# Second-layer memory weights and shared key/value weights loaded during the last two experts, gathered rows in another buffer

### What is the reference?

```python
mem_kv = jnp.einsum('bmd,ldf->lbmf', mem_prompt, w_mem_kv)      # both layers
...
for l in range(DEPTH):
    if l >= N_A_LAYERS and shared is None:
        kv = x @ p['w_kv_shared']                               # x: after layer 0, MoE included
    ...
    x = layernorm(DN_ALPHA * x + mix, p['ln1_g'][l], p['ln1_b'][l])
    ffn = grouped_moe(x, ...)   # y = sum_e gate[:, e] * (silu(t @ w_gate[e]) * (t @ w_up[e])) @ w_down[e]
    x = layernorm(DN_ALPHA * x + ffn, p['ln2_g'][l], p['ln2_b'][l])
```

### Which lines change?

The two tensors of the memory projection and its features go to the buffer `gu_one` (that of experts 1, 4, 7, 10, 13) and are loaded one expert earlier. `w_kv_shared` goes to the same places as before, but its first piece is loaded after the down projection of expert 13 and the other two after the gate and up of expert 14. `back` moves to the start of the ring (the buffers of expert 15's gate and up weights). The loads of `w_in_b` now wait for the layer norm of all three tiles, those of the cached keys and values come ahead of them, and ScalarE's wait for the same layer norm ahead of some copies is gone.

```diff
--- before.py
+++ after.py
@@ -216,7 +216,7 @@
         zm = Region(Z + 3 * D)
         gu_one_at = zm.at
         gu_one = zm.cut(2 * SLOT).rearrange("p (u k f) -> p u k f", u=2, k=KC)
-        back = Region(gu_one_at).cut(2, 3, D)
+        back = Region(0).cut(2, 3, D)
 
         xs_at = zm.at
         x_rows = zm.cut(XGW // P, D)
@@ -376,9 +376,10 @@
         WARM = ([128] * 6, [0] * 6)
         T_LAG, O_LAG = 2, 3
 
-        w_mem = [ring[i][:, :].rearrange("p (k f) -> p k f", k=KC) for i in (0, 2)]
-        mem_in1 = ring[3][:, 0:2 * D].rearrange("p (t d) -> p t d", t=2)
-        mem_feat1 = ring[3][:, 2 * D:4 * D].rearrange("p (k m) -> p k m", k=KC)
+        one = Region(gu_one_at)
+        w_mem = [v[:, :].rearrange("p (k f) -> p k f", k=KC) for v in (ring[0], one.cut(SLOT))]
+        mem_in1 = one.cut(2, D)
+        mem_feat1 = one.cut(KC, MEM)
         w_ina = [ring[2 + i][:, 0:4 * A_IN].rearrange("p (k f) -> p k f", k=4) for i in range(2)]
         w_uq = ring[4][:, 0:3 * AH * QKD].rearrange("p (k f) -> p k f", k=3)
         w_q = arena[:, 0:3 * AH * P].rearrange("p (k h f) -> p k h f", k=3, h=AH)
@@ -501,6 +502,10 @@
                 src = ins["expert_w_down"][l].rearrange("e (h p c) n -> e p h c n", h=2, c=2)
                 for h in range(2):
                     sp.dma_start(dn[j][:, h], src[bass.ds(e, 1), :, h].rearrange("o p c n -> (o p) c n")).then_inc(s, 16)
+
+            def load_kvs(c):
+                kvs = ins["w_kv_shared"].rearrange("(p k) f -> p k f", k=KC)
+                sp.dma_start(w_kvs[c], kvs[:, :, 512 * c:512 * (c + 1)]).then_inc(w_in[f"kvs{c}"], 16)
 
             def experts(l, before_gu0, before_down, before_gu1):
 
@@ -525,9 +530,14 @@
                         sp.wait_ge(down_done, NE * l + e + 1)
                         load_down(l, e + 3, e % 3, dn_in[e % 3])
                 if l == 0:
-                    sp.wait_ge(up_done, NE - 1)
+                    sp.wait_ge(up_done, NE - 2)
                     sp.dma_start(mem_in1, ins["mem_prompt"][0].rearrange("(t p) d -> p t d", p=P)).then_inc(mem_in_s, 16)
                     load_mem(1)
+                    sp.wait_ge(down_done, NE - 2)
+                    load_kvs(0)
+                    sp.wait_ge(up_done, NE - 1)
+                    for c in (1, 2):
+                        load_kvs(c)
                 sp.wait_ge(starts_ready, l + 1)
                 more = sp.value_load(flag[0:1, 0:1], min_val=0, max_val=1)
                 sp.wait_ge(up_done, NE * (l + 1))
@@ -541,26 +551,16 @@
                         load_down(l, e, 0, ov[l]["ov_w"])
                     sp.wait_ge(ov[l]["ov_y"], (PASSES - 1) * NE)
 
-            def load_kvs(c):
-                kvs = ins["w_kv_shared"].rearrange("(p k) f -> p k f", k=KC)
-                sp.dma_start(w_kvs[c], kvs[:, :, 512 * c:512 * (c + 1)]).then_inc(w_in[f"kvs{c}"], 16)
-
             half_loads("out0", ins["w_out"][0], "qm")
             experts(0, "kq2", "kq2", "outs0")
             sp.wait_ge(down_done, NE)
-            for t in range(3):
-                sp.wait_ge(back_in[t], 32)
-            load_kvs(0)
+            sp.dma_start(k_past, ins["cache_diff_k"][0].rearrange("(t p) h m d -> p t (h m d)", p=P)).then_inc(diff_in, 16)
             sp.wait_ge(proj_ready, job_end("memkv1"))
-            for c in (1, 2):
-                load_kvs(c)
+            sp.dma_start(v_all[:, 2:4, :], ins["cache_diff_v"][0].rearrange("(t p) h d -> p t (h d)", p=P)).then_inc(diff_in, 16)
+            sp.wait_ge(ln_done, 6)
             inb = ins["w_in_b"][0].rearrange("(p k) f -> p k f", k=KC)
             for i in range(2):
                 sp.dma_start(w_inb[i], inb[:, 4 * i:4 * i + 4, :]).then_inc(w_in["inb"], 16)
-
-            sp.dma_start(k_past, ins["cache_diff_k"][0].rearrange("(t p) h m d -> p t (h m d)", p=P)).then_inc(diff_in, 16)
-            sp.wait_ge(ln_done, 6)
-            sp.dma_start(v_all[:, 2:4, :], ins["cache_diff_v"][0].rearrange("(t p) h d -> p t (h d)", p=P)).then_inc(diff_in, 16)
             sp.wait_ge(*emptied(job_end("memkv1") - 1))
             store_mem(1, mem_raw1[:, 0], mem_v1)
             for dst, src in ((mem_raw1[:, 1], ins["cache_mem_k"][1, 0]), (smem_v1, ins["cache_mem_v"][1, 0])):
@@ -1300,8 +1300,6 @@
             def new_kv(t):
                 for c, b in jobs(f"kvs{t}"):
                     moves = kvs_moves(t, c, b)
-                    if c:
-                        ac.wait_ge(ln_done, 6)
                     for d, s in moves[:-1]:
                         own(nc.scalar.copy(d, s))
                     out_of(nc.scalar.copy(*moves[-1]))
```

### What does the profiler show before the change?

How to read it: one execution, slowest core, us unless ns; L and a number is a source line. 1 busy time by engine, 2 the same in 40 slices (tenths; PEclk the granted TensorE clock), 3 DMA queues, 4 the chain that set the end, 5 groups by cost and what they waited for, 6 DMA issues and landing times.

```text
span 974.3 us, 9957 instructions
## 1 busy us (share of the span) xinstructions
PE 807.6 (83%) x3956; PEld 401.4 (41%) x3956; DVE 331.4 (34%) x731; ACT 184.0 (19%) x446; POOL 44.0 (5%) x58
## 2 busy tenths in 40 slices
PE   6989999988799978787699789889887998878650
PEld 4666777453333322222344666644433332222210
DVE  1025454263422221222531343436442322122128
ACT  1213334010221111110200144600103211111010
POOL 1021000002000000000200000000110000000010
PEclk9988999979989999999989897989798999889885
DMA  9633009465989999999693600571589999999943
GB/s 358 202 113 132 1 1 370 192 259 201 409 331 425 426 425 428 421 429 395 213 405 97 246 2 1 230 332 71 245 296 381 374 428 424 428 423 428 422 151 107
DMA packets 43872, 273.30 MB, mean 281 GB/s; under 512 B 6424, under 2 KB 11230, under 8 KB 26160
## 3 DMA queue, kind: packets, MB, share of 16 engines
q1 hardware_dynamic: 32032, 243.66, 61.0%
q0 software_dynamic: 5888, 19.95, 6.2%
q10 hardware_dynamic: 5904, 9.04, 2.7%
HBM read 253.88 MB, written 18.73 MB: 280 GB/s over the span
## 4 chain that ended last, share of the span: by engine, by line
PE 52%; DMA 25%; DVE 11%; SPq 6%; ACT 3%; issue 2%; ACTq 1%; POOL 1%; DVEq 0%; POOLq 0%
DMA arena<-in_expert_w_up 22%; PE bank L883 16%; PE bank L831 6%; PE bank L897 5%; PE bank L1117 5%; PE bank L814 3%; SPq L472 2%; PE bank L750 2%; PE bank L802 2%; PE bank L795 1%; PE bank L906 1%; PE bank L728 1%; PE bank L1082 1%; DMA arena<-expert_rows,out_row 1%; PE bank L647 1%
## 5 line engine op out<-in xcount | busy, mean ns | idle before, releaser
L883 PE MATMUL bank<-arena 128*64 128x512 f32 x1024 | 248.7, 644 | 57.2 <-DMA arena<-in_expert_w_up 42.2
L883 PEld LDWEIGHTS bank<-arena 128*64 128x64 f32 x1024 | 79.1, 148 | 223.7 <-issue 169.2
L897 PE MATMUL bank<-arena 128*64 128x512 f32 x512 | 116.9, 598 | 16.6 <-DVE arena L1745 16.6
L1745 DVE COPY arena<-bank 128x256 f32<-128x256 f32 x32 | 13.6, 424 | 274.1 <-PE bank L890 274.1
L897 PEld LDWEIGHTS bank<-arena 128*64 128x64 f32 x512 | 33.9, 136 | 77.5 <-issue 54.8
L1311 ACT ACTIVATE arena<-bank 128x256 f32<-128x256 f32 x32 | 12.3, 384 | 274.1 <-PE bank L883 274.1
L831 PE MATMUL bank<-arena 128*128 128x512 f32 x128 | 57.1, 608 | 1.3 <-ACT arena L1173 1.3
L1753 DVE RECIPROCAL arena<-arena 128x256 f32<-128x256 f32 x32 | 56.1, 1753 | 1.1
L1117 PE MATMUL bank<-arena 128*128 128x512 f32 x96 | 44.4, 625 | 5.4 <-DMA arena<-in_w_kv_shared 4.6
L814 PE MATMUL bank<-arena 128*128 128x288 f32 x128 | 38.8, 464 | 4.1 <-DVE arena L1851 4.1
L1333 ACT COPY arena<-bank 128x512 f32<-128x512 f32 x32 | 18.8, 587 | 105.7 <-PE bank L897 105.7
(11 more groups left out here) (249 smaller groups left out, 882.1 us busy)
## 6 DMA issues: line engine op xcount, KB each, us to landing
arena<-in_expert_w_gate SPq DMA_DIRECT2D x32, 2048.0 KB, 19.2
arena<-in_expert_w_up SPq DMA_DIRECT2D x32, 2048.0 KB, 23.9
arena<-in_expert_w_down SPq DMA_DIRECT2D x64, 1024.0 KB, 26.3
arena<-in_w_out SPq DMA_DIRECT2D x4, 2048.0 KB, 9.8
expert_rows<-arena ACTq DMA_DIRECT2D x64, 128.0 KB, 7.6
arena<-in_w_kv_shared SPq DMA_DIRECT2D x3, 2048.0 KB, 10.7
arena<-in_w_mem_kv SPq DMA_DIRECT2D x2, 2048.0 KB, 20.6
arena<-sorted_rows POOLq DMA_DIRECT2D x2, 2048.0 KB, 9.1
```

What stands on the lines that cost most here:

```text
L883: last = mm(bank[j][64 * half:64 * half + 64, :].rearrange("p (u f) -> p u f", u=2), slots[:, k, 0:CAP], w[:, :, k, 256 * half:256 * half ...
L897: last = mm(bank[3 + j][64 * n:64 * n + 64, :], hid_t[:, j, c, 64 * half:64 * half + 64], w[:, half, c, 512 * n:512 * n + 512], start=(hal ...
```

### How fast was the old version?

| what | value |
|---|---|
| median of 3 runs | 978.5 us (975.52 to 980.4) |
| profiled execution, its own time | 976.06 us |
| its span in the trace | 974.3 us |
| TensorE matmul busy | 807.6 us (83%) |
| VectorE busy | 331.4 us (34%) |
| ScalarE busy | 184.0 us (19%) |
| GpSimd busy | 44.0 us (5%) |
| data moved by DMA | 273.30 MB, mean 281 GB/s |
| mean granted TensorE clock | 0.918 of full |

### What was predicted before the run?

The prediction took a chain from the last expert's store through gathers to the shared projection as the bound. Its terms, -0.3 + 4.7 + 2 to 4 + 1 less a regain, gave about +6.5 us: 984.5 us, range 977.5 to 991.

### What happened to the run time?

The kernel now needs 0.63% more time.

| | median | lowest to highest | runs |
|---|---|---|---|
| before | 978.22 us | 967.78 to 983.92 | 22 |
| after | 983.12 us | 974.98 to 989.97 | 22 |

The ratio is 1.0063 with a 95% interval of 1.0039 to 1.0087: the changed kernel is slower, by 0.0063 x 978.2 = 6.2 us (3.8 to 8.5). The ratio is that of the fast runs and not the quotient of the two medians, which differ by 4.9 us. Its profiled execution was its quickest one (974.98 us, span 973.2 us), and its first 454 us, where little is changed, went by 5.3 us sooner than in the trace of before. So the two spans can't be compared as a whole; the stretch that the change touches can. I measure it from the start of the last expert's last group of down matmuls (L897) to the first matmul of the shared projection (L1117).

The account below looks back on a forecast made before the run.

Parts of the forecast that it names:

- That the load was not what the shared projection waited for: Ahead of the shared projection: VectorE's copy ends at 486.93, matmuls start at 487.19, so early weights give back about 0.25 us.
- The store: 4.7 us later: Store of the last expert's rows: lands in 7.0 us under the weight stream against 2.3 us in quiet queues.
- The stream's end at about 478 us: DMA engines: 6 MB more behind the expert weights, full to about 463 us, keep them busy another 15 us.
- The gathers: 2 to 4 us more: Gathers of the expert rows, 5.6 us each: estimated 2 to 4 us more under the rest of the stream.
- The chain from the combine to the projection keeps its 13 us: From tile 0's combine to the shared matmuls: the chain of some 13 us keeps its length.
- A microsecond of clock: TensorE ahead of the shared matmuls: idles longer, which may cost it a microsecond of clock.
- The memory weights: no gain: Memory projection: loading its weights earlier gains nothing; its matmuls start at 467.78 behind a copy and end at 481.75.
- The regain of about 2 us: Gathers: later ones no longer wait, which takes something off the summed loss, leaving about +6.5 us.

### Why was the prediction right, and which of its steps missed?

The forecast was 984.5 us, slower; measured was 983.12 us, a ratio of 1.0063 (1.0039 to 1.0087) to before. What held the passage and what the early weights would delay was right. The size of the store's delay, the end of the stream, a microsecond of clock and a regain of 2 us were not.

**The main cause.** The 6 MB of shared key/value weights, asked for during the last two experts, fill the DMA engines just when the last expert's rows are stored and all tokens' rows are gathered, and the start of the shared projection hangs on both. The store took 2.40 us before and 5.45 with the change, the second gather of tile 0 5.7 and 8.8 us up to the combine. With those weights asked for only after the gathers, and the rest of the change kept, the kernel took 975.21 us (ratio 0.9989, 0.9955 to 1.0024), and the stretch from the last down matmuls to the shared projection was 27.9 us, against 28.2 before and 34.2 with the change.

**That the load was not what the shared projection waited for.** The forecast read the 4.57 us which the trace put down to the load as hardly anything to gain (0.25 us), since VectorE's copy of the transposed tile ended only 0.26 us before the matmuls began. Right (the copy ended at 486.93, the matmuls began at 487.19): with the weights there early, TensorE waited 4.08 us for that copy. The kernel before with the first 2 MB piece alone asked for early even took 982.45 us, ratio 1.0044.

**The store: 4.7 us later.** Right in kind, too large in size: it rose from 2.40 to 5.45 us, by 3.05 us. The 7.0 us that the forecast used was the median over the stores beside the experts' weights, from issue to landing, and the 2.3 us that of the last two. Timed the same way, the last two took 5.3 us with the change. Why these lost less than the stores between the experts stays open; another kernel, with 2 MB asked for early, has 5.41 us for the same step.

**The stream's end at about 478 us.** Missed. That was in the time of the trace before, 14 us after the last store began (463.85). With the change the store began at 458.53, and the last piece of the shared weights, issued at 453.3, landed 28.1 us later, at 481.4, which is 23 us after it. The forecast counted 15 us for the 6 MB alone; in that time the DMA engines carried the store and the gathers as well, and the stream lay beside all of tile 0's gathers.

**The gathers: 2 to 4 us more.** Right, as an estimate without a row behind it: 5.7 us from the issue of tile 0's second gather to its combine became 8.8, which is 3.1 us. With the weights asked for between the last store and the gathers, the store took 2.40 us, the gathers 9.29 us, and the kernel 980.57 us (ratio 1.0043). With 2 MB asked for early in the kernel before, it was the reverse, 5.41 and 5.25 us. The two delays are separate: 3.5 us and 2.4 us of stretch alone, 6.0 together, each from one trace.

On how such transfers share the engines, the Trainium skill, DMA: Bandwidth & Descriptors, section "Queues, rings and completion order", says that each engine goes round between the queue rows that have work, a packet at a time. The trace agrees as far as it shows this: the store, on ScalarE's queue, landed in 5.45 us although SyncE's queue still held shared weights that took 28.1 us or more from issue to landing. It was slowed and not put behind them.

**The chain from the combine to the projection keeps its 13 us.** Right: 487.19 - 474.05 = 13.1 us before, 487.87 - 474.88 = 13.0 after, so nothing of the delay was regained on it. In it the transposes of tile 0 end 3.6 us before VectorE's copy of them begins (481.59 + 1.04 = 482.63 and 486.25), and 3.3 us after the change (483.79 and 487.08), since VectorE combines and normalizes tile 1 in between. So the last wait ahead of the projection comes from this order of VectorE's work; no run tried another.

**A microsecond of clock.** Not seen in the time. With the change TensorE stood idle longer ahead of tile 0's shared matmuls (5.53 us before the transposes, which followed directly in the trace of before), and the mean granted clock of the stretch fell from 0.98 to 0.90 of 2.4 GHz. The 8 transposes took 1.97 us in place of 1.04 (granted clock 0.50 from 482 to 487 us, the lower level of 1.2 GHz), but they ended 3.3 us before the copy, off the path. And the 48 matmuls behind took 22.52 us and not 23.57. In the three trial kernels (all weights after the gathers, after the last store, the first piece alone early) they took 23.80, 23.73 and 22.58 us, with no order by idle time. The 2.1 us which the changed kernel's trace regained up to the first scores of the second layer's differential attention (552.03 - 487.87 = 64.2 against 553.44 - 487.19 = 66.3) are of this kind: 1.05 us of them lie in these 48 matmuls and 1.03 in 16 later ones (6.84 and 5.81 us). Whether they belong to the change stays open; the whole kernels can't settle it, as they lost 6.2 us by the ratio (3.8 to 8.5) and 4.9 by the medians, with 6.0 in the stretch.

**The memory weights: no gain.** Right: asked for 15.4 us sooner (420.74 against 436.16), they landed at about the same point, 420.74 + 36.8 = 457.5, which is 3.9 us after the start of the last down matmuls, against 436.16 + 26.8 = 463.0, which is 4.0 us after it. In both kernels they are asked for after all expert weights of the layer, and those kept the queue busy, so an earlier issue only waited longer.

**The regain of about 2 us.** Not there. The forecast's terms add up to -0.3 + 4.7 + 3 + 1 = 8.4 us with the gathers at their middle, and it took that down to 6.5 us for what later gathers would regain. Nothing was regained (the chain of 13 us kept its length). (On the 978.5 us of before this makes 985.0, and 984.5 was forecast.) The stretch came out 6.0 us longer: the store had been taken 1.65 us and the clock 1 us too large, and the regain took off 1.9 us that never came back. These errors nearly cancel; that the total came so near is partly luck.

### What carries over to other kernels?

Before weights are asked for earlier, look at what else wants the DMA engines in that time: small transfers on the critical chain (a store, then gathers of its rows) ran in 2.4 and 5.3 us here on quiet engines and in 5.4 and 9 us beside a stream. A wait that no buffer needs may be there to keep such a stream behind the chain; here, taking it away cost 0.6%. And a wait put down to a load is worth only what lies between it and the second-last thing that the engine needed, here a copy that ended 0.26 us before the matmuls began. That copy stood behind another tile's work on VectorE, which is where to look next.

### What was not expected of the hardware?

SyncE's own issuing was slow while much was still asked for ahead of it. SyncE's timeline of the changed kernel (start, duration of the issue instructions):

```profile
435.04 25.53 SPq L508 DMA_DIRECT2D arena<-in_w_kv_shared  x3
461.95 3.83 SPq L557 DMA_DIRECT2D arena<-in_cache_diff_k  x1
```

The view of the shared weights' loads in the same kernel (duration of an issue in ns, least, median and greatest; then from issue to landing):

```profile
L508 SPq DMA_DIRECT2D arena<-in_w_kv_shared x3: 657/7277/17511, 435.0 to 453.3; - x3
...
DMA to landing us min/median/max: 28.1/29.1/33.7
```

and in the kernel before:

```profile
L546 SPq DMA_DIRECT2D arena<-in_w_kv_shared x3: 540/648/1113, 478.6 to 482.4; - x3
```

The three issues took 0.7, 17.5 and 7.3 us, 25.4 together; the same three in the kernel before took 2.3 together, when no other load was under way at the first of them. The issue of the memory weights rose likewise, from 0.47 us at 436.16 to 8.76 at 420.74. That a full queue holds the issue back is an inference; the profile doesn't show how full it is. So the cached keys, which need only the last expert's end at 457.3, were asked for at 461.95 and landed 21.1 us later, at 483.1; the forecast had expected them to go out later. In this kernel nothing waited for them.
